# Opening of a hybrid short-conv and pooling block: first weight unit beside the first tile's x, and C and u of the first head taken on x without its norm factor

## What was changed

1. `raw` takes the tile; for tile 0 it lies in the part of XG that the second tile's operand takes later. VectorE makes the raw operand of tile 0 while x lands, and takes no squares any more; ScalarE takes all 16.
2. In the first step C and u are taken on the raw operand, with the statistic's matmul of the same block after each pair; v and B are still taken on the normed one. The square of the norm factor (x_rs2) is multiplied in at C*u, for both tiles.
3. The place-0 unit waits for nothing; the second tile's x is requested when the second unit has landed, not the first.
4. The second tile's statistic is spread: 4 of its blocks in the first step, one for each k from 1 to 12 in the second, where before 6 were in the first and 10 in the first five k of the second. Its raw operand is made in three parts (0 to 3, 4 to 9, 10 to 15) around the first step's convolution and gate.

```diff
--- before.py
+++ after.py
@@ -369,9 +369,9 @@
-        def raw(k):
-
-            return F0[:, 28 + k, :]
+        def raw(t, k):
+
+            return XG[:, 16 + k, :] if t == 0 else F0[:, 28 + k, :]
...
@@ -481,8 +481,7 @@
                 for kc in range(lo, hi):
-                    src = ac if kc % 2 == 0 or t == 1 else dv
-                    q.wait_ge(src.sem, src.at("x_sq", t, kc))
+                    q.wait_ge(ac.sem, ac.at("x_sq", t, kc))
                     ones_mm(b[:], sqv("x_sq", t, kc), kc == 0, kc == KC - 1).then_inc(
...
@@ -516,30 +515,35 @@
                         bs = {c[0]: bank("in", p, s, c[0]) for c in cols(s)}
-                        for two in (cols(s)[:2], cols(s)[2:]):
-                            if two[0][0] == "v":
-                                halos(0, lo=2)
-                                bank_ring.give("halo", 0)
-                            unit_ready(two[0][1])
-                            for k in range(KC):
-                                q.wait_ge(dv.sem, dv.at("xg", p, par, k))
-                                for name, st, col in two:
-                                    i = q.matmul(bs[name][:], lhsT=wv(st, k, col), rhs=xg(par, k), start=k == 0, stop=k == KC - 1)
-                                    if k == KC - 1:
-                                        i.then_inc(mm.sem, mm.tick(("in", p, s, name)))
-                                if two[0][0] == "v" and k >= 10:
-                                    first_norm(1, k - 10, k - 9)
+                        unit_ready(("in", p, j, 0))
+                        for k in range(KC):
+                            q.wait_ge(dv.sem, dv.at("raw", 0, k))
+                            for name, st, col in cols(s)[:2]:
+                                i = q.matmul(bs[name][:], lhsT=wv(st, k, col), rhs=raw(0, k), start=k == 0, stop=k == KC - 1)
+                                if k == KC - 1:
+                                    i.then_inc(mm.sem, mm.tick(("in", p, s, name)))
+                            first_norm(0, k, k + 1)
+                        halos(0, lo=2)
+                        bank_ring.give("halo", 0)
+                        for k in range(KC):
+                            q.wait_ge(dv.sem, dv.at("xg", p, par, k))
+                            for name, st, col in cols(s)[2:]:
+                                i = q.matmul(bs[name][:], lhsT=wv(st, k, col), rhs=xg(par, k), start=k == 0, stop=k == KC - 1)
+                                if k == KC - 1:
+                                    i.then_inc(mm.sem, mm.tick(("in", p, s, name)))
+                            if k >= 12:
+                                first_norm(1, k - 12, k - 11)
                         return
...
                         for k in range(KC):
-                            if k < 5:
-                                first_norm(1, 6 + 2 * k, 8 + 2 * k)
-                            q.wait_ge(dv.sem, dv.at("raw", k))
+                            if k >= 1 and k < 13:
+                                first_norm(1, 3 + k, 4 + k)
+                            q.wait_ge(dv.sem, dv.at("raw", 1, k))
                             for name, st, col in cols(s):
-                                i = q.matmul(bs[name][:], lhsT=wv(st, k, col), rhs=raw(k), start=k == 0, stop=k == KC - 1)
+                                i = q.matmul(bs[name][:], lhsT=wv(st, k, col), rhs=raw(1, k), start=k == 0, stop=k == KC - 1)
                                 if k == KC - 1:
...
@@ -861,7 +865,6 @@
             i.then_inc(mm.sem, mm.tick(("halo_stat",)))
-            first_norm(0)
             for p in range(2):
...
@@ -916,12 +919,9 @@
                 for kc in range(lo, hi):
-                    if kc % 2 == 0 or t == 1:
-                        out = sq_take("x_sq", t, kc)
-                        q.wait_ge(x_in[t][kc // 2].sem, x_in[t][kc // 2].at("x", t, kc // 2))
-                        act(AF.Square, out, x0(t, kc), ("x_sq", t, kc))
-                    else:
-                        sq_ring.take("x_sq", t, kc)
+                    out = sq_take("x_sq", t, kc)
+                    q.wait_ge(x_in[t][kc // 2].sem, x_in[t][kc // 2].at("x", t, kc // 2))
+                    act(AF.Square, out, x0(t, kc), ("x_sq", t, kc))
                 if hi == KC:
...
@@ -1023,10 +1023,16 @@
                     if p == 0 and s == 0:
-                        E0(s)
-                        first_norm(1, 0, 10)
+                        q.wait_ge(mm.sem, mm.at("in", p, s, "C"))
+                        act(AF.Copy, mov(0), ps("in", p, s, "C")[:], ("C", p, s), ("bank", "in", p, s, "C"))
+                        q.wait_ge(mm.sem, mm.at("halo", s))
+                        act(AF.Copy, small[:, 0:2], ps("halo", s)[:, 14:16], ("haloC", s))
+                        first_norm(1, 0, 8)
                         E1(s)
-                        first_norm(1, 10)
+                        first_norm(1, 8, 12)
+                        q.wait_ge(dv.sem, dv.at("cu", p, s))
+                        act(AF.Copy, carry_cu[:, 0, :], wide(0)[:, TT:TT + 2], ("carry_cu", 0, 0))
+                        first_norm(1, 12)
                         y_square(s)
...
@@ -1269,23 +1275,15 @@
-            def first_squares():
-                for kc in range(1, KC, 2):
-                    old = sq_ring.before.get(("x_sq", 0, kc))
-                    if old is not None:
-                        src = mm if mm.has("sq", *old) else ac
-                        q.wait_ge(src.sem, src.at("sq", *old))
-                    q.wait_ge(x_in[0][kc // 2].sem, x_in[0][kc // 2].at("x", 0, kc // 2))
-                    tt(sqv("x_sq", 0, kc), x0(0, kc), x0(0, kc), ALU.mult, ("x_sq", 0, kc))
-
-            def raw_operand():
-                for k in range(KC):
-                    q.wait_ge(x_in[1][k // 2].sem, x_in[1][k // 2].at("x", 1, k // 2))
-                    q.tensor_scalar(out=raw(k), in0=x0(1, k), scalar1=cst(C_G0 + k), scalar2=None, op0=ALU.mult).then_inc(
-                        dv.sem, dv.tick(("raw", k)))
+            def raw_operand(t, lo, hi):
+                for k in range(lo, hi):
+                    q.wait_ge(x_in[t][k // 2].sem, x_in[t][k // 2].at("x", t, k // 2))
+                    q.tensor_scalar(out=raw(t, k), in0=x0(t, k), scalar1=cst(C_G0 + k), scalar2=None, op0=ALU.mult).then_inc(
+                        dv.sem, dv.tick(("raw", t, k)))
...
                 q.wait_ge(ac.sem, ac.at("x_rs", t))
+                tt(Tt[3 - t][:], Tt[t][:], Tt[t][:], ALU.mult, ("x_rs2", t))
                 for kc in range(KC):
...
@@ -1363,13 +1361,16 @@
                     held = ("bank", "in", p, s, "u") if j < J0 else ("bank", "ia", p, j) if par == 0 else ("cu", p, s)
-                    if (p, s) == (0, 1):
+                    if p == 0 and s < 2:
                         tt(cu[:, 2:2 + TT], C[:, :], u[:, :], ALU.mult, held)
+                        q.wait_ge(dv.sem, dv.at("x_rs2", t))
                         own()
-                        tt(cu[:, 2:2 + TT], cu[:, 2:2 + TT], Tt[2][:], ALU.mult, ("cu", p, s))
+                        tt(cu[:, 2:2 + TT], cu[:, 2:2 + TT], Tt[3 - t][:], ALU.mult, ("cu", p, s))
                     else:
                         tt(cu[:, 2:2 + TT], C[:, :], u[:, :], ALU.mult, ("cu", p, s), held)
-                    if t == 0:
+                    if (p, s) == (0, 0):
+                        pass
+                    elif t == 0:
                         q.wait_ge(ac.sem, ac.at("haloC", s))
...
@@ -1458,12 +1459,16 @@
                     if p == 0 and s == 0:
+                        q.wait_ge(ac.sem, ac.at("haloC", s))
+                        tt(cu[:, 0:2], small[:, 0:2], ps("halo", s)[:, 30:32], ALU.mult, ("cu0", p, s), ("bank", "halo", s))
+                        q.wait_ge(dv.sem, dv.at("xg", 0, 0, KC - 1))
+                        raw_operand(1, 0, 4)
                         E0(s)
-                        raw_operand()
+                        raw_operand(1, 4, 10)
                         gate(s)
+                        raw_operand(1, 10, KC)
                         window_sums(p, s)
                         first_operand(1)
-                        tt(Tt[2][:], Tt[1][:], Tt[1][:], ALU.mult)
                         continue
...
@@ -1813,7 +1818,7 @@
                 stt(xgh[:, kc, :], xhalo[:, kc, :], cst(C_G0 + kc), sc("halo")[:, 0:HALO], ALU.mult, ("xgh",), ("sc", "halo"))
-            first_squares()
+            raw_operand(0, 0, KC)
             first_operand(0)
...
@@ -1862,11 +1867,9 @@
                     q.wait_ge(CONV_OF("wq", st[2]).sem, CONV_OF("wq", st[2]).at("wq", st[2]))
-                if PLACE[st] == 0:
-                    q.wait_ge(x_in[0][4].sem, x_in[0][4].at("x", 0, 4))
-                elif PLACE[st] == 1:
+                if PLACE[st] == 1:
                     q.wait_ge(x_in[0][6].sem, x_in[0][6].at("x", 0, 6))
-                elif PLACE[st] < 4:
+                elif 1 < PLACE[st] < 4:
```

(2 more changed lines are left out.)

## What the kernel has to compute

```python
h = rms_norm(x, ln_mix_pre)                     # x * rsqrt(mean(x*x) + EPS) * g
proj = einsum("bsd,de->bse", h, w_in)           # D_MODEL 2048 -> 3*1024 + 1024
gate_b, gate_c, u, v = split(proj, ...)
y_conv = gate_b * short_conv_causal(gate_c * u, conv_w)     # 3 taps
y_conv = rms_norm_plain(y_conv per head of 128)
pooled = multiscale_pool_causal(v)              # windows 2, 4, 8, 16
y_pool = rms_norm_plain(einsum("bsgc,gcd->bsgd", pooled, pool_w)) * pool_scale
mixed = concatenate([y_conv, y_pool])
x = x + rms_norm(mixed @ w_out, ln_mix_post)
# then x = x + rms_norm(SwiGLU(rms_norm(x))), untouched here
```

## Where the time went without the edit

| | before |
|---|---|
| median of 3 runs | 2422.71 us (2422.04 to 2913.6) |
| profiled execution, time | 2420.4 us |
| profiled execution, span of its slowest core | 2418.8 us |
| spans of the 8 cores | 2413.1 to 2418.8 us |
| PE busy | 2345.7 us (97%) |
| DVE busy | 1300.4 us (54%) |
| ACT busy | 659.0 us (27%) |
| chain that ended last: PE / DVE / DMA | 89% / 4% / 3% |
| granted TensorE clock | 0.993 to 0.995 of full speed |

### One profiled run, no edit

One profiled execution on the slowest core, in us unless ns is written; L12 is line 12 of the kernel. 1 busy time (PEld: TensorE's weight loads), 2 busy tenths in 40 slices (PEclk: granted clock), 3 DMA queues, 4 the chain that ended last, 5 costly groups with the idle time before them and its releaser, 6 DMA issues.

```text
span 2418.8 us, 31179 instructions; the slowest of 8 cores (2413.1 to 2418.8 us)
## 1 busy us (share of the span) xinstructions
PE 2345.7 (97%) x11007; PEld 1068.5 (44%) x11227; DVE 1300.4 (54%) x1956; ACT 659.0 (27%) x1207; POOL 143.8 (6%) x253
## 2 busy tenths in 40 slices
PE   6999999999999999999999999999999999999995
PEld 2444444444444444444444444444444444444442
DVE  5766546556465547333667763754545454643236
ACT  3333444133333221011223334422222222211111
POOL 0000000000000000000111000000000000000001
PEclk9999999999999999999999999999999999999997
DMA  9798678679798555767696636756444444456747
GB/s 210 124 140 123 218 230 171 127 126 147 128 157 138 93 87 101 160 148 239 176 155 113 125 118 233 205 126 110 88 86 90 87 88 87 75 124 144 211 146 139
DMA packets 71545, 338.32 MB, mean 140 GB/s; under 512 B 7904, under 2 KB 10208, under 8 KB 48864
## 3 DMA queue, kind: packets, MB, share of 16 engines
q0 software_dynamic: 36112, 241.71, 54.5%
q1 hardware_dynamic: 35280, 94.60, 12.0%
HBM read 464.73 MB, written 65.54 MB: 219 GB/s over the span
## 4 chain that ended last, share of the span: by engine, by line
PE 89%; DVE 4%; DMA 3%; issue 2%; ACT 1%; SPq 0%; DVEq 0%; POOL 0%; ACTq 0%; POOLq 0%
PE bank L74 89%; DMA unit<-wst_dp 1%; DVE XG L86 1%; DMA unit<-wst_in 1%; DVE F L86 1%; DVE F L80 1%; ACT tt L77 1%; DMA F<-xt 1%; DVE unit L80 0%; DVE XG L80 0%; SPq L92 0%; DVE tt L80 0%; ACT F L77 0%; ACT L77 0%; DVE F L83 0%
## 5 line engine op out<-in xcount | busy, mean ns | idle before, releaser
L74 PE MATMUL bank<-XG,unit 128*128 128x512 bf16 x7803 | 1738.4, 379 | 17.5 <-DVE F L80 1.9
L74 PEld LDWEIGHTS bank<-XG,unit 128*128 128x128 bf16 x7968 | 778.3, 98 | 950.4 <-issue 17.2
L77 ACT ACTIVATE tt<-bank 128x512 f32<-128x512 f32 (+2 forms) x593 | 352.6, 596 | 1097.6 <-PE bank L74 921.1
L74 PE MATMUL bank<-F,unit 128*128 128x512 bf16 x2529 | 569.1, 379 | 5.6 <-DMA unit<-wst_dp 2.0
L74 PEld LDWEIGHTS bank<-F,unit 128*128 128x128 bf16 x2576 | 251.5, 98 | 308.4 <-issue 6.2
L80 DVE TENSOR_TENSOR unit<-unit 128x1024 bf16<-128x1024 bf16 (+1 forms) x480 | 302.5, 669 | 28.9 <-PE bank L74 8.9
L80 DVE TENSOR_TENSOR bank<-bank,tt 128x512 f32<-128x512 f32 x152 | 106.3, 700 | 337.4 <-PE bank L74 327.1
L80 DVE TENSOR_TENSOR tt<-bank,tt 128x512 f32<-128x512 f32 x134 | 92.6, 691 | 205.3 <-PE bank L74 194.8
L80 DVE TENSOR_TENSOR F<-bank,tt 128x512 bf16<-128x512 f32 (+1 forms) x145 | 100.0, 691 | 117.2 <-PE bank L74 96.0
L77 ACT ACTIVATE tt<-F 128x512 bf16<-128x512 f32 (+1 forms) x150 | 92.2, 628 | 248.6 <-DVE F L80 206.0
L80 DVE TENSOR_TENSOR tt<-tt 128x512 f32<-128x512 f32 (+1 forms) x150 | 103.3, 690 | 104.4 <-ACT tt L77 94.9
(11 more groups left out here) (52 smaller groups left out, 517.5 us busy)
## 6 DMA issues: line engine op xcount, KB each, us to landing
unit<-wst_gu POOLq DMA_DIRECT2D x92, 1024.0 KB, 10.5
unit<-wst_in POOLq DMA_DIRECT2D x32, 1024.0 KB, 14.0
unit<-wo_bf POOLq DMA_DIRECT2D x32, 1024.0 KB, 8.6
unit<-wst_dp POOLq DMA_DIRECT2D x32, 896.0 KB, 10.6
unit<-wq_bf POOLq DMA_DIRECT2D x16, 1024.0 KB, 8.6
F<-xt SPq DMA_DIRECT2D x55, 256.0 KB, 5.6
F<-xt SPq DMA_DIRECT2D x27, 512.0 KB, 10.6
XG<-xt SPq DMA_DIRECT2D x21, 512.0 KB, 11.5
```

The source lines that it names most:

```text
L74: return self.engine.matmul(out, **kw) if self.engine is not None else Nothing()
L77: return self.engine.activation(**kw) if self.engine is not None else Nothing()
```

## Expected

TensorE, busy 97% of the span, was taken as the bound. Second step at 39.3 us, plus 13.2 for the statistic (52.5), plus 19.5 of chain, gave uninterrupted running from 72.0 instead of 72.4: 0.4 us gained, 2422 us, range 2416 to 2427.

## Measured

Change in run time: +0.42%.

The changed kernel is slower: 1.0042 times the time before, with a 95% interval of 1.0028 to 1.0056. Its runs took 2431.65, 2432.11 and 2432.61 us, those of the kernel before 2421.97, 2422.04 and 2422.71 us, so the loss is about 10 us.

What follows compares the result with a forecast made beforehand.

Steps and rivals of the forecast that it cites:

- Only the point from which TensorE runs without a stop counts, and it hangs on the second tile's statistic: Opening: with TensorE busy 97% of the span, the change can move only this point, from 72.41 to 72.0 us.
- the chain from root to resumption: After the second tile's statistic: root, 16 operand pieces on VectorE, first head, its square; unchanged at 19.5 us.
- The spread statistic takes 13.2 us from the start of the second step: Second step: 12 steps of five matmuls at 0.22 us, 13.2 us, ending at 52.5 us; before it ended at 52.9.
- x complete at 24.5 us, the first tile's operand at 38.5: First tile: weights beside x delay x from 20 to 24.5 us; norm 3.3 and operand 10.7 us later give 38.5.
- The second step starts at about 39.3 us, because the operand is done at 38.5: Opening on TensorE: the second tile's matmuls start at about 39.3 us, following the first tile's operand at 38.5 us.
- The sum: Whole opening: statistic's end at 52.5 us plus the 19.5 us behind it gives 72.0 instead of 72.4, a 0.4 us gain.
- The strongest way to the other side: the unit costs x the full 6.5 us, the statistic ends near 56, time 2426: Opening transfers: unit costs x 6.5 us or more, second tile's x starts later, statistic ends near 56; 2426 us, no chance given.
- 2416 to 2427 us: Whole kernel: range around the predicted 2422 us, with a chance of 0.99 of staying within 2%.

## Looking back

### Why the prediction was wrong

The main cause of the slowdown is where the change puts the second tile's norm statistic in TensorE's queue. Its last 12 of 16 matmuls are spread one by one over 12 of the 16 rounds of the second step, where before the last 10 were taken in pairs in its first five rounds. The statistic therefore ends 14.8 us after the step began, not 5.8 us (times of the slowest core), and the root that ScalarE takes of it begins 10.75 us later (63.66 us instead of 52.91). Behind the root hangs a chain of 19.3 us, mostly on VectorE: the second tile's operand, its first head, and that head's square. TensorE meets the end of this chain at 82.94 us instead of 72.41, and 10.5 of the 11.8 us between the two spans have arisen by then. With the statistic alone made dense again in the changed kernel the loss fell from 10.1 to 3.0 us (2424.1 beside 2421.1); with the statistic alone spread in the kernel before, it was 9.1 us (2430.2 beside 2421.1), and the root began 13.2 us after the second step on every core instead of 5.87. The changed transfers alone cost the kernel before 4.1 us (2425.2 beside 2421.1). The two don't add up: with the statistic spread, the rest of the change (the transfers, and C and u taken early) puts the chain back by only 2.1 us more on the slowest core (63.66 against 61.54) and 1.3 us on the mean of the cores (61.1 against 59.8).

The prediction, step by step:

- *Only the point from which TensorE runs without a stop counts, and it hangs on the second tile's statistic.* Right as far as the next resumption, and the chain from root to resumption was right in size too: 19.5 us said, 19.28 measured, and 19.3 to 19.7 on the slowest cores of the variants. What was not seen is how far this chain reaches. With the second tile's first head statistic taken behind v and B of the third step instead of ahead of them, so that the 7.6 us wait became 0.68 us, the kernel still took 2431.4 us, 9.3 over the kernel before, as 6.05 us of waiting returned at the end of that step and behind it.
- *The spread statistic takes 13.2 us from the start of the second step.* Right, and 14.8 measured on the slowest core; the rest is matmuls at half clock at the start of the step (granted clock 0.50 from 51 to 53 us), and on six of the 8 cores the root came 13.2 us after the step's start.
- *x complete at 24.5 us, the first tile's operand at 38.5.* Early by 1.4 and 2.7 us: the last x was used from 25.93, and the operand pieces ran from 30.49 to 41.2.
- *The second step starts at about 39.3 us, because the operand is done at 38.5.* This is the step that failed: it started at 48.77 (47.5 on the mean of the cores, 46.5 before), and it is the only reason why the spread statistic looked harmless. The sum took an early start of 7.7 us and set it against the statistic's 7.4 us; the early start did not exist. The sum had no term for the landing of the second unit (the weights of v and B), which was requested at 25.03 and landed at 35.24, none for half-clock matmuls after this stop (v and B took until 45.6), and none for the second tile's x, requested on the landing of that unit: TensorE waited 3.14 us more, until 48.77, for a PSUM bank that ScalarE emptied only after squaring x pieces that had just come in.
- *The strongest way to the other side: the unit costs x the full 6.5 us, the statistic ends near 56, time 2426.* The direction was this one, and the second tile's x was indeed requested later (35.19 us instead of 27.00), but the statistic ended at 63.6, because the same terms were missing: an end near 56 still has the step begin at about 42.8 us (56 - 13.2), earlier than the 47.04 of the kernel before.
- *2416 to 2427 us.* Too narrow on the slow side; 2432.1 lies 5 us above it.

Two further points on which the runs bear. Bringing the request for the second tile's x back behind the first unit did not help but took the loss from 10.1 to 14.5 us (2435.6 us): the second unit then took 13.6 us to land instead of 10.2. The Trainium skill, "DMA: Bandwidth & Descriptors", section on queues, rings and completion order, has a DMA engine take turns between the queues that have work for it, a packet at a time. Here x goes out on SyncE's queue and the unit on GpSimd's, and the longer landing agrees with such sharing; that it goes packet by packet no run here shows. And the clock's share is small: TensorE's granted clock was 0.50 in the windows that follow the 7.6 us stop, and 34 filler matmuls in the stop kept it at 1.00 and took 2.3 us off the loss (2429.9 beside 2422.1). The changed kernel's 64 matmuls after the wait took 16.09 us, with the filler 13.97. The Trainium skill, "TensorE: Matmul & The Clock Gate", Part 1, has the idle state as the 1.2 GHz one, which activity releases; these rows agree.

What isn't settled: whether C and u on the raw operand are worth anything by themselves. The changed kernel with a dense statistic (2424.1) and the kernel before with the changed transfers (2425.2) differ by 1.1 us, and the root begins 1.0 us earlier on the mean of the cores (55.2 against 56.2), both in the direction of a small gain, but the intervals of the times overlap, and the order of the statistic differs a little between the two. Nor is it shown why the time goes with the mean over the cores rather than with the slowest one.

### What to carry to other kernels

When work is moved to another place in an engine's queue, look at who waits for its last instruction, not at how smoothly it fills in. Here a reduction whose result starts a chain of 19 us on another engine was cheapest as early in the queue as its inputs allowed, even though it delays matmuls that nobody waits for. In a sum over an opening, write down for each stage the landing of every transfer that it needs, and for each request what it waits on: a request that waits for another transfer's landing adds up with it. In a kernel whose bound engine is 97% busy, look also for the engine that is busy without a pause behind one event; VectorE, at 54% over the whole, was that engine in this stretch. An early start that pays for a later cost has to be shown by the latest of its inputs.

### What was unexpected of the hardware

- Where a transfer was requested when another had landed, the DMA engines stood all but empty for about 2 us: 20 GB/s from 25 to 27 us, and 0 from 35 to 37 us. The 1 MB unit, alone on the engines, took 10.2 us from request to landing, and moved 127 to 156 GB/s in the windows from 27 to 33 us, at a busy share of the DMA engines of 0.77 to 1.10, where x moved over 300 at 1.02 to 1.06.
- The kernel's first matmuls of 512 columns start at 0.43 us intervals instead of 0.22 although the granted clock is shown as 1.00 (from 16.4 to 19 us in the changed kernel, where weight loads lie 0.43 us apart); the clock's column shows 0.50 only around later stops.
- The cores differ in when they get through the opening, though all run the same program: in the changed kernel the root began at 58.15 us on the first and at 63.91 on the last of the 8.
